# Retention outputs in two runs, the third merge by token halves, and earlier last sums at a block boundary

## The diff under test

The products that make a retention head's output are issued kind by kind: all eight of values by masked scores, then all seven of state by queries, where they alternated chunk by chunk. The panel of the second pair's keys is cut into two token halves, and the square sums of head 1 stand between them. The third merge makes the high and low parts of the first token half, and those of the second half are made during the first eight output panels; the last tile's sum is made in two halves. At the end of the first block the root for the first token half goes to a place of its own, so the last sums no longer wait for the finished tiles; four of these tiles move behind the last squares, and the last sums move on TensorE from the middle of the second block's first half panel to its end.

```diff
-            if half:
-                pe.wait_ge(x_fin, KT)
+                pe.wait_ge(*rstd.upto(DEPTH - 1, 1))
             pe.matmul(RSTD, ones[:], SQSUM[:, cols(half)], start=True, stop=True).then_inc(summed.sem, 1)
...
+            def half_panel(L, name, half):
+
+                p = PAN1[name]
+                if half == 0:
+                    pe.wait_ge(s.w_split, L * NP + p + 3)
+                    pe.wait_ge(*A.room(L, name))
+                mm = three_pass_half(pe, psA[:, A.buf(name), cols(half)], env.Whi[:, p % 2], env.Wlo[:, p % 2],
+                                     [Hhi[:, k] for k in range(KT)], [Hlo[:, k] for k in range(KT)], KT, P, half,
+                                     s.panel_begun if half else None)
+                if half:
+                    mm.then_inc(A.filled_sem, 1)
...
-                    mm = pe.matmul(ps[:, ring.buf(use), c], V[:, c], SM[:, c], start=True, stop=n == 0)
-                    if n:
-                        mm = pe.matmul(ps[:, ring.buf(use), c], ST[rows, c], QX[rows, c], start=False, stop=True)
+                    pe.matmul(ps[:, ring.buf(use), c], V[:, c], SM[:, c], start=n % (NT // 2) == 0, stop=False)
+                for n in range(1, NT):
+                    c = slice(n * P, (n + 1) * P)
+                    mm = pe.matmul(ps[:, ring.buf(use), c], ST[rows, c], QX[rows, c], start=False,
+                                   stop=n % (NT // 2) == NT // 2 - 1)
...
+                half_panel(L, ("rk", 1), 0)
                 head_squares(L, 1)
-                panel(L, ("rk", 1), Hhi, Hlo)
+                half_panel(L, ("rk", 1), 1)
...
-                    pe.wait_ge(*m_hi.upto(L, k + 1))
-                    pe.wait_ge(*m_lo.upto(L, k + 1))
-
                 for n, (half, j) in enumerate(OUTS):
+                    def arrived(k):
+                        pe.wait_ge(*m_hi.upto(L, half * KT + k + 1))
+                        pe.wait_ge(*m_lo.upto(L, half * KT + k + 1))
...
-                                    s.panel_begun, arrived if n == 0 else None).then_inc(out_filled.sem, 1)
+                                    s.panel_begun, None if j else arrived).then_inc(out_filled.sem, 1)
...
-                    act.activation(Hhi[:, j], X[:, j], ACT.Copy).then_inc(m_hi.sem, 1)
+                    act.activation(Hhi[:, j, cols(0)], X[:, j, cols(0)], ACT.Copy).then_inc(m_hi.sem, 1)
...
+                    if n < KT:
+                        if n == KT - 1:
+                            act.wait_ge(*merged.upto(L, 2 * KT + 1))
+                        act.activation(Hhi[:, n, cols(1)], X[:, n, cols(1)], ACT.Copy).then_inc(m_hi.sem, 1)
...
-                        dve.tensor_tensor(X[:, j], X[:, j], wk[:, j], ALU.add).then_inc(merged.sem, 1)
+                        for c in (slice(0, SEQ),) if j < KT - 1 else (cols(0), cols(1)):
+                            dve.tensor_tensor(X[:, j, c], X[:, j, c], wk[:, j, c], ALU.add).then_inc(merged.sem, 1)
...
-                        dve.wait_ge(*m_hi.upto(L, j))
-                        dve.tensor_tensor(Hlo[:, j - 1], X[:, j - 1], Hhi[:, j - 1].bitcast(F32), ALU.subtract)\
-                            .then_inc(m_lo.sem, 1)
+                        merged_low(L, j - 1, 0)
...
+                    if n < KT:
+                        merged_low(L, n, 1)
...
-                    if n >= 2 * KT - 2 and L + 1 == DEPTH:
+                    if n == 2 * KT - 2 and L + 1 == DEPTH:
                         for t in range(4):
-                            finished(0, n % 2 * 4 + t)
+                            finished(0, t)
                 add_out_square(L, 2 * KT - 1)
                 if L + 1 == DEPTH:
+                    for t in range(4, KT):
+                        finished(0, t)
                     means(1)
...
-                        if half == 0 and k == KT // 2:
-                            if L:
-                                sums(pe, L, 1)
-                            else:
-                                env.last_sums(pe, 1)
+                        if half == 0 and k == KT // 2 and L:
+                            sums(pe, L, 1)
...
                     for b, name in enumerate((("g", 0), ("a", 0))):
+                        if L == 0 and half == 0 and b:
+                            env.last_sums(pe, 1)
```

More of the change, by code:

```diff
@@ L587, in first_block @@
         b_hi, b_lo = (Tally(sem(n), 2 * HEADS + 2 * B1_TILES) for n in ("b_hi", "b_lo"))
-        merged = Tally(sem("merged"), 2 * KT)
+        merged = Tally(sem("merged"), 2 * KT + 1)
         c_out = Tally(sem("c_out"), B1_TILES)
@@ L591, in first_block @@
         r_sq, r_rs, r_out = (Tally(sem(n), HEADS) for n in ("r_sq", "r_rs", "r_out"))
-        m_hi, m_lo = Tally(sem("m_hi"), KT), Tally(sem("m_lo"), KT)
+        m_hi, m_lo = Tally(sem("m_hi"), 2 * KT), Tally(sem("m_lo"), 2 * KT)
         dve_step, root_step = Chain(sem("dve_step"), 2), Chain(sem("root_step"))
@@ L610, in first_block @@
         OUT, RSTD, ROOT2 = [psA[:, b, 0:HALF] for b in (0, 1)], psT[:, 1, HALF:], psT[:, 1, 0:HALF]
+        LAST_RSTD = [rraw[:, 1, 0:HALF], RSTD]
         SQ, SQ2, MEAN2, ROOT1 = (psT[:, 1, 0:HALF], psT[:, 0, 0:HALF]), psT[:, 0, HALF:], rraw[:, 0, 0:HALF], rraw[:, 0, HALF:]
@@ L933, in tensor @@
                     panel(L, ("branch", 2, j), Bhi, Blo, B1_TILES)
-                def arrived(k):
-                    pe.wait_ge(*m_hi.upto(L, k + 1))
-                    pe.wait_ge(*m_lo.upto(L, k + 1))
                 for n, (half, j) in enumerate(OUTS):
+                    def arrived(k):
+                        pe.wait_ge(*m_hi.upto(L, half * KT + k + 1))
+                        pe.wait_ge(*m_lo.upto(L, half * KT + k + 1))
                     p = PAN1[("out", j, half)]
@@ L1127, in norm_root @@
                     act.activation(ROOT1, RSTD, ACT.Exp, scale=-0.5)
-                act.activation(RSTD, RSTD, ACT.Exp, scale=-0.5).then_inc(rstd.sem, 1)
+                act.activation(LAST_RSTD[half] if L == DEPTH else RSTD, RSTD, ACT.Exp, scale=-0.5).then_inc(rstd.sem, 1)
             def root_twice(half):
@@ L1378, in last_merge, with merged_low @@
                         dve.wait_ge(*A.drained(L, use))
-                        dve.tensor_tensor(X[:, j], X[:, j], wk[:, j], ALU.add).then_inc(merged.sem, 1)
+                        for c in (slice(0, SEQ),) if j < KT - 1 else (cols(0), cols(1)):
+                            dve.tensor_tensor(X[:, j, c], X[:, j, c], wk[:, j, c], ALU.add).then_inc(merged.sem, 1)
                     if j:
-                        dve.wait_ge(*m_hi.upto(L, j))
-                        dve.tensor_tensor(Hlo[:, j - 1], X[:, j - 1], Hhi[:, j - 1].bitcast(F32), ALU.subtract)\
-                            .then_inc(m_lo.sem, 1)
+                        merged_low(L, j - 1, 0)
+            def merged_low(L, j, half):
+                c = cols(half)
+                dve.wait_ge(*m_hi.upto(L, half * KT + j + 1))
+                dve.tensor_tensor(Hlo[:, j, c], X[:, j, c], Hhi[:, j, c].bitcast(F32), ALU.subtract)\
+                    .then_inc(m_lo.sem, 1)
             def values(L, h):
@@ L1485, in means @@
                 dve.wait_ge(mean2, 2 * half + 1)
-                dve.tensor_tensor(MEAN2, MEAN2, RSTD, ALU.mult).then_inc(mean2, 1)
+                dve.tensor_tensor(MEAN2, MEAN2, LAST_RSTD[half], ALU.mult).then_inc(mean2, 1)
             def joined(half):
                 dve.wait_ge(root2, half + 1)
-                dve.tensor_tensor(MEAN2, MEAN2, RSTD, ALU.mult).then_inc(both, 1)
+                dve.tensor_tensor(MEAN2, MEAN2, LAST_RSTD[half], ALU.mult).then_inc(both, 1)
             def finished(half, j):
                 c = cols(half)
-                dve.scalar_tensor_tensor(out=X[:, j, c], in0=X[:, j, c], scalar=fing[:, j:j + 1], in1=RSTD,
+                dve.scalar_tensor_tensor(out=X[:, j, c], in0=X[:, j, c], scalar=fing[:, j:j + 1], in1=LAST_RSTD[half],
                                          op0=ALU.mult, op1=ALU.mult).then_inc(x_fin, 1)
```

## The computation

```python
def retention(q, k, v):
    ...
    inner = jnp.einsum('bhncd,bhnmd->bhncm', qc, kc) * dmask[None, :, None]
    inner = jnp.einsum('bhncm,bhnme->bhnce', inner, vc)
    ...
    cross = jnp.einsum('bhncd,bhnde->bhnce', qc, prev) * xi[None, :, None, :, None]
    out = (inner + cross).transpose(0, 2, 3, 1, 4).reshape(b, s, R_HEADS, R_V_DIM)
    out = rms_norm(out)
    return out.reshape(b, s, R_WIDTH)

def hybrid_layer(x, norm_g, w_in, attn_lambda, attn_subln_g, conv_w, w_branch, w_out, layer):
    ...
    merged = g[:, :, 0] * (branches[0] @ w_branch[0])
    for i in range(1, N_BRANCH):
        merged = merged + g[:, :, i] * (branches[i] @ w_branch[i])
    return x + (merged @ w_out).astype(x.dtype)

def first_block(...):
    for layer in range(DEPTH):
        x = hybrid_layer(...)
    return rms_norm(x, final_norm_g).astype(x.dtype)
```

## The kernel as it stood

| what | value |
|---|---|
| median of three runs | 3729.73 us (3728.04 to 3730.86) |
| the profiled execution, its own time | 3733.77 us |
| its span in the profile | 3731.9 us |
| TensorE matmul busy | 3623.8 us, 97% |
| TensorE weight load busy | 2798.9 us, 75% |
| VectorE busy | 1812.8 us, 49% |
| ScalarE busy | 1081.7 us, 29% |
| GpSimd busy | 1392.4 us, 37% |

### Its profile

How to read it: one execution, slowest core, us unless ns; L and a number is a source line. 1 busy time by engine, 2 the same in 40 slices (tenths; PEclk the granted TensorE clock), 3 DMA queues, 4 the chain that set the end, 5 groups by cost and what they waited for, 6 DMA issues and landing times.

```text
span 3731.9 us, 42407 instructions
## 1 busy us (share of the span) xinstructions
PE 3623.8 (97%) x16512; PEld 2798.9 (75%) x16512; DVE 1812.8 (49%) x2220; ACT 1081.7 (29%) x1779; POOL 1392.4 (37%) x670
## 2 busy tenths in 40 slices
PE   6999999999999999999999999999999999999999
PEld 5767788887878767788887877777666678776667
DVE  4774022223145675113223245884666579556653
ACT  3344111102212335100101212123465331445542
POOL 2222344432356222344432347443422255342224
PEclk9999999999999999999999999999999999999999
DMA  4111111111124101111111114211100231111012
GB/s 154 35 29 32 54 51 46 50 46 34 37 96 144 35 29 32 51 53 44 48 51 34 34 55 137 98 46 34 46 29 26 77 126 51 34 46 34 29 65 93
DMA packets 69643, 209.22 MB, mean 56 GB/s; under 512 B 7536, under 2 KB 8560, under 8 KB 68976
## 3 DMA queue, kind: packets, MB, share of 16 engines
q1 hardware_dynamic: 48960, 159.08, 14.4%
q10 hardware_dynamic: 20528, 47.91, 3.6%
HBM read 185.99 MB, written 20.97 MB: 55 GB/s over the span
## 4 chain that ended last, share of the span: by engine, by line
PE 88%; DVE 7%; ACT 3%; issue 1%; DMA 0%; POOL 0%; SPq 0%; ACTq 0%; DVEq 0%; POOLq 0%
PE psA L496 46%; PE psT L477 17%; PE psA L477 7%; PE psA L1817 3%; PE psT L1885 2%; PE psT L765 2%; PE psA L717 2%; PE psT L1799 1%; PE psT L701 1%; PE psT L1862 1%; DVE Hlo L2311 1%; DVE b_wk L2334 1%; PE psT L1859 1%; PE psT L496 1%; PE psT L1794 1%
## 5 line engine op out<-in xcount | busy, mean ns | idle before, releaser
L443 POOL TENSOR_TENSOR Whi<-stage,credit 128x1024 fp32r<-128x1024 f32 (+1 forms) x332 | 595.6, 1794 | 2294.4 <-PE psA L496 1179.2
L446 POOL TENSOR_TENSOR Wlo<-stage,Whi 128x1024 fp32r<-128x1024 f32 (+1 forms) x332 | 796.5, 2399 | 26.0
L496 PE MATMUL psA<-Hhi,Whi 128*128 128x512 f32 x2240 | 702.4, 395 | 0.4 <-DVE b_ypad L2324 0.4
L496 PE MATMUL psA<-Hlo,Whi 128*128 128x512 f32 x2240 | 690.9, 390 | 0.0
L496 PE MATMUL psA<-Hhi,Wlo 128*128 128x512 f32 x2240 | 690.5, 389 | 0.0
L496 PEld LDWEIGHTS psA<-Hhi,Whi 128*128 128x128 f32 x2240 | 420.4, 188 | 99.4 <-issue 14.0
L496 PEld LDWEIGHTS psA<-Hlo,Whi 128*128 128x128 f32 x2240 | 421.1, 188 | 88.3
L496 PEld LDWEIGHTS psA<-Hhi,Wlo 128*128 128x128 f32 x2240 | 421.1, 188 | 88.1
L477 PE MATMUL psT<-Hhi,Whi 128*128 128x512 f32 x1024 | 421.2, 411 | 17.1 <-issue 6.9
L477 PE MATMUL psT<-Hhi,Wlo 128*128 128x512 f32 x1024 | 405.3, 396 | 0.0
L477 PE MATMUL psT<-Hlo,Whi 128*128 128x512 f32 x1024 | 404.7, 395 | 0.0
(11 more groups left out here) (324 smaller groups left out, 4880.9 us busy)
## 6 DMA issues: line engine op xcount, KB each, us to landing
stage<-in_w SPq DMA_DIRECT2D x264, 512.0 KB, 3.5
stage<-in_w SPq DMA_DIRECT2D x68, 256.0 KB, 2.6
xs<-X ACTq DMA_DIRECT2D x8, 2048.0 KB, 8.4
b_wk<-xs ACTq DMA_DIRECT2D x32, 256.0 KB, 4.7
b_wk<-xs ACTq DMA_DIRECT2D x14, 512.0 KB, 5.9
rope<-in_ropes ACTq DMA_DIRECT2D x4, 1024.0 KB, 5.0
out<-b_wk ACTq DMA_DIRECT2D x8, 512.0 KB, 2.6
b_wk<-in_x ACTq DMA_DIRECT2D x4, 512.0 KB, 10.1
```

What stands on the lines that cost most here:

```text
L443: pool.tensor_tensor(Whi[:, b, 0:n], stage[:, b, 0:n], credit[:, 0:1].broadcast_to([P, n]), ALU.add).then_inc(s.w_hi, 1)
L446: pool.tensor_tensor(Wlo[:, b, 0:n], stage[:, b, 0:n], Whi[:, b, 0:n].bitcast(F32), ALU.subtract).then_inc(s.w_split, 1)
L496: mm = pe.matmul(dst[h], w[:, cols], r[k][:, h * HALF:(h + 1) * HALF], start=first and k == order[0] and r is rhi and w is whi, stop=last ...
```

## Forecast, written ahead of the run

TensorE, busy 97% of the span, was taken to bound the kernel. Savings of 17 us (outputs), about 5 (square sums), about 6 (merge) and about 2.5 (boundary) were summed to 30 us: 3699 us, range 3691 to 3709.

## Measured

About level: a run takes 0.47% less time than it did.

The changed kernel takes 3711.25 us (median of five runs, 3710.71 to 3712.59), against 3729.52 us before (five runs too, 3726.44 to 3730.86): a ratio of 0.9953, 95% interval 0.9943 to 0.9964, or 18.3 us faster. The forecast was 30 us.

What follows compares the result with a forecast made beforehand.

Steps and rivals of the forecast that it cites:

- the square sums of head 1: Retention: with half a panel between outputs and sums, the square is long ready; 2.7 us a layer, about 5 us.
- The third merge: First output panel's 6.1 us wait for low parts, both layers: half-width steps shorten the last tile's way; about 6 us.
- the boundary between the blocks: Finished tiles moved behind last squares bring last sums some 2 us forward; chain through scaled tiles ends about 2.5 us earlier.
- The retention outputs: Outputs grouped by kind take an estimated 3.9 us a head instead of 5.95; 2.1 us on eight heads, 17 us.
- the rest of the idle time: TensorE at the boundary: remaining idle time is filled with work that only changes its place; no size of its own.
- The rival of the forecast: Filled-bank adds slow outputs; extra vector and scalar steps delay output panels 0.5 us each; near 3740 us; slower given 0.02.

## Looking back

### Why the prediction was wrong

Kernel time fell from 3729.5 to 3711.25 us, 18.3 us, where 30 us were forecast with a range of 3691 to 3709 us. By the stretches the retention part gave 25.5 us and the merge 1.9 us, and the boundary between the blocks took 9.1 us back; the forecast had 22, 6 and 2.5 us. So the gain is that of the retention part, and the main cause of the shortfall is an operand at the boundary that the change moved from PSUM to SBUF: the VectorE products that read it there wait for GpSimd, which costs that stretch 12.2 us.

The retention outputs: the forecast was 17 us for issuing a head's products kind by kind, where 128-row and 64-row products had alternated, and about 5 us for the square sums of head 1, which no longer follow their outputs at once. The mechanism held and the size was a little short. A head's outputs fell from 5.95 to 3.64 us, 2.3 us on each of eight heads, and the square sums no longer wait; from the first panel after attention to the end of retention the two layers gained 12.1 and 13.4 us, 25.5 us in all, and with this part alone the kernel took 3705.5 us. The heads are 18.5 us of that, and the 7.0 us left are the square sums, about 2.9 and 4.2 us in the two layers where 2.7 each were forecast. The second is larger because TensorE's clock, which fell with the idle microsecond, stayed low for longer: in the kernel before, the mean granted clock behind the sums was 1.00 again in layer 0, but 0.59 over the next 2.9 us in layer 1, after 0.50 over the sums themselves. In the changed kernel it is 1.00 over both.

The alternation of 128-row and 64-row products was the cost, and not that they add to a filled bank: the 14 records that add take 1.83 us in one run, 0.131 us each, as 64-row records elsewhere (0.128). The start times in the kernel before say the same:

```profile
834.89 0.48 PE L856 MATMUL psA<-b_wk 64*128 64x128 f32 x2
835.30 0.49 PE L854 MATMUL psA<-b_wk 128*128 128x128 f32 x2
835.72 0.49 PE L856 MATMUL psA<-b_wk 64*128 64x128 f32 x2
836.13 0.49 PE L854 MATMUL psA<-b_wk 128*128 128x128 f32 x2
```

Every pair of records starts 0.41 or 0.42 us after the one before it, where two records take 0.24 to 0.26 us in a run of one kind. Only the 64-row product adds to columns that have just been filled, and the step from it to the next 128-row product is as long as the step to it. The Trainium skill, "TensorEngine Tiling (Array Packing)", section Key Properties, says that changing the tiling mode drains TensorE; the trace agrees as far as the price goes, since with the alternation gone a head lost 2.3 us at the same number of records; that it is a drain no row shows.

The third merge, whose high and low parts are now made for the first token half alone before the output panels begin: the forecast was 6 us, as good as the whole 6.1 us that TensorE waited for its low parts, because the last tile's way through half-width steps would be shorter by more than that. This term was mis-sized: the wait fell only to 4.4 us, and the two layers gained 1.2 and 0.7 us. VectorE's rows before, and then those of the changed kernel, show what stood in the way:

```profile
1094.55 1.67 DVE L1379 TENSOR_TENSOR X<-X,b_wk 128x1024 f32<-128x1024 f32 x1
1096.14 4.51 DVE L1382 TENSOR_TENSOR Hlo<-X,Hhi 128x1024 fp32r<-128x1024 f32 x2
```

```profile
1080.97 4.14 DVE L1400 TENSOR_TENSOR X<-X,b_wk 128x512 f32<-128x512 f32 x2
1085.04 1.28 DVE L1408 TENSOR_TENSOR Hlo<-X,Hhi 128x512 fp32r<-128x512 f32 x2
```

The low parts did become short (two in 1.28 us, where two of full width took 4.51 us), but the last tile's sum, in two halves, took 4.14 us where the full one had taken 1.67 us. Both halves read two SBUF operands. The first took 1.35 us; the second took 2.86 us, from 1082.25 to 1085.11, beside a split of GpSimd that ran from 1081.86 to 1084.57, and though nothing needs it yet it stands ahead of the low parts in VectorE's order. The full sum had run beside splits as well (1092.94 to 1095.14 and 1095.22 to 1098.44) and had been held up less, so that how the two engines meet counts too; whether the order alone would mend this was not tried.

The boundary between the blocks: the forecast was a gain of 2.5 us, with the rest of the idle time "filled with work that only changes its place". This is the step that failed, and it is the main cause of the shortfall. The stretch from the first token half's sums to the last scaled tile of the second half rose from 59.25 to 68.36 us, a loss of 9.1 us. The forecast took it that the products which change their place keep their cost (2.71 us for four finished tiles). The change of order was sound; what I passed over is that giving the first-half root a place of its own moved it from PSUM to SBUF. The products that read it then have two SBUF operands, and while GpSimd splits weights they wait for it: one mean took 2.68 us where it had taken 0.69, the join 1.50 where it had taken 0.69, and four finished tiles 6.20 where they had taken 2.71. The first two made VectorE 2.8 us late, the scaled tiles behind them slid under the next splits (2.03 and 2.18 us a pair, against 0.74 and 1.78), and TensorE, which waits for VectorE's sums of each output panel, was slowed from one panel in 5.5 us to one in 7.2. With the root written to both places, and read from PSUM while splits run, the same order of work took 56.1 us in that stretch and the kernel 3700.9 us, 10.3 us less. With the root in both places but only the means and the join reading PSUM the stretch took 60.7 us and the kernel 3703.6 us. With the boundary as before, and retention and merge as changed, it took 59.2 us and the kernel 3706.3 us. So the new order is worth 3.1 us when the root stays in PSUM, near the 2.5 us forecast, and its place in SBUF costs 12.2 us.

The rival of the forecast had two parts: outputs slow because they add to a filled bank, which the 0.131 us a record above refutes, and extra VectorE and ScalarE steps that hold up the output panels by some 0.5 us each. The second did not happen where it was put: no wait for the second halves of the merge is in the trace, and with the boundary as before they were still there while the stretch was as short as in the kernel before. Nor does the rival's "near 3740 us" follow from its terms: with the 17 us gone and merge and boundary cancelled, the 5 us of the square sums are left, which is near 3725 us.

### What to carry to other kernels

When a change gives a value a new place, read where that place is: an operand moved from PSUM to SBUF can make a second SBUF operand, and the price shows only beside a busy GpSimd. An engine that is half idle on average can still set the pace of one stage, as VectorE does between two output panels here; a delay of 2.8 us there came out as 7.7 us, since it shifted later work under the other engine's instructions. When a tile's step is cut in two, consider letting the half that is waited for go through to its end before the other begins; the second half's 2.86 us ahead of the low parts speaks for it, though no run here tried it.

### What the runs showed of the hardware

Four products of two SBUF operands took 6.20 us with GpSimd's splits beside them, and four others of the same kind 2.73 us without; the mean that met a split ended 0.56 us after it. With one operand in PSUM the mean took 0.69 us beside a split and the four products 2.72 us. I had not expected a single stalled product to cost most of a split (2.68 us for 0.69, beside a split of 2.40) and then to carry the next ones with it. The Trainium skill, "SBUF — State Buffer", section Who interferes with whom, says that a VectorE instruction with two SBUF inputs contends with a GpSimd instruction that reads SBUF, and that one with at most one does not, outside of certain faster modes; the trace agrees, with 2.68 us against 0.69 us for the mean.
